# Six instead of four weight slots in the expert pass, and 24 modulation rows of the third layer summed in the first FFN

**Profile.** The page is one execution under the profiler, slowest core; times in us unless marked ns, Lnnn a source line. Parts: engine busy times, 40 slices in busy tenths (PEclk is TensorE's granted clock), DMA queues, the critical chain, the costliest instruction groups (busy, mean ns, idle before and its releaser), DMA issues.

```text
span 2903.8 us, 39304 instructions
## 1 busy us (share of the span) xinstructions
PE 2848.0 (98%) x16450; PEld 2308.5 (79%) x16450; DVE 942.8 (32%) x2168; ACT 516.1 (18%) x1019; POOL 93.7 (3%) x181
## 2 busy tenths in 40 slices
PE   7999999999899999999999999989999999999999
PEld 6789889878888388568738856778898897789888
DVE  2654332354311011111102103465255325643330
ACT  3331000323200000000000002232221023331210
POOL 0000110000000000000000000000001100000000
PEclk9999999999899999999999999999999999999999
DMA  8436765424299989979998995233366543233432
GB/s 366 182 145 225 267 249 223 162 104 172 105 426 425 393 323 423 398 316 409 413 384 329 424 391 230 110 116 116 145 226 248 221 189 118 91 114 146 176 126 95
DMA packets 71311, 705.72 MB, mean 243 GB/s; under 512 B 7904, under 2 KB 8160, under 8 KB 31584
## 3 DMA queue, kind: packets, MB, share of 16 engines
q1 hardware_dynamic: 45648, 610.40, 53.0%
q0 software_dynamic: 25488, 92.81, 8.5%
HBM read 702.13 MB, written 1.05 MB: 242 GB/s over the span
## 4 chain that ended last, share of the span: by engine, by line
PE 70%; DVE 2%; ACT 1%; issue 0%; DVEq 0%; ACTq 0%
PE psum L922 28%; PE psum L1150 14%; PE psum L1161 7%; PE psum L1190 7%; PE psum L1187 4%; PE psum L937 4%; PE psum L1121 1%; PE psum L986 1%; PE psum L1201 1%; PE psum L1072 1%; PE psum L946 1%; PE psum L1036 1%; PE psum L1138 1%; PE psum L978 0%; PE psum L993 0%; PE psum L1057 0%
## 5 line engine op out<-in xcount | busy, mean ns | idle before, releaser
L922 PE MATMUL psum<-hT,ring 128*128 128x256 f32 x4544 | 994.6, 380 | 0.0
L922 PEld LDWEIGHTS psum<-hT,ring 128*128 128x128 f32 x4544 | 859.9, 190 | 122.2 <-ACT work L1442 3.3
L1150 PE MATMUL psum<-work,ring 128*128 128x128 f32 x3584 | 409.8, 275 | 0.0
L1150 PEld LDWEIGHTS psum<-work,ring 128*128 128x128 f32 x3584 | 407.6, 193 | 1.7 <-issue 1.5
L922 PE MATMUL psum<-work,ring 128*128 128x256 f32 x1624 | 353.4, 379 | 0.0
L922 PEld LDWEIGHTS psum<-work,ring 128*128 128x128 f32 x1624 | 308.1, 190 | 42.5 <-ACT work L1311 0.7
L1161 PE MATMUL psum<-ring,work 128*64 128x256 f32 x1792 | 205.7, 382 | 0.0
L1190 PE MATMUL psum<-ring,work 128*128 128x512 f32 x448 | 200.7, 599 | 0.0
L1190 PEld LDWEIGHTS psum<-ring,work 128*128 128x128 f32 x448 | 82.5, 190 | 115.2 <-issue 115.2
L1161 PEld LDWEIGHTS psum<-ring,work 128*64 128x64 f32 x1792 | 123.7, 137 | 63.4
L2100 DVE CUSTOM_DVE_ANT_0 mod_in<-mod_in,c_rows,cols 128x1024 f32<-128x1024 f32 x128 | 160.1, 1278 | 41.8 <-DMA mod_in<-in_mods 41.8
(11 more groups left out here) (228 smaller groups left out, 1917.0 us busy)
## 6 DMA issues: line engine op xcount, KB each, us to landing
ring<-in_m SPq DMA_DIRECT2D x112, 2048.0 KB, 11.2
ring<-in_m SPq DMA_DIRECT2D x64, 1792.0 KB, 9.3
ring<-in_w_in SPq DMA_DIRECT2D x46, 2048.0 KB, 8.2
mod_in<-in_mods POOLq DMA_DIRECT2D x176, 512.0 KB, 6.9
ring<-in_up SPq DMA_DIRECT2D x22, 2048.0 KB, 8.0
ring<-in_f SPq DMA_DIRECT2D x11, 2048.0 KB, 8.3
ring<-in_down SPq DMA_DIRECT2D x16, 1408.0 KB, 6.7
ring<-in_w_o SPq DMA_DIRECT2D x8, 2048.0 KB, 8.2
```

The costliest lines, as they stand in the source:

```text
L922: last = mm(gbank(it["bank"])[:, j, :], wt[:, k, col0 + j * P:col0 + (j + 1) * P], rhs[:, k0 + k, :], start=(n == 0), stop=(n == total - 1))
L1150: last = mm(o[:, j * P:(j + 1) * P], wt[:, k, j * P:(j + 1) * P], picked[0][:, k, :], start=(k == 0), stop=(k == DK - 1))
```

**Starting point.**

| | before |
|---|---|
| median of 3 runs | 2903.25 us (2899.6 to 2904.4) |
| profiled execution, its own time | 2905.51 us |
| span of the profile | 2903.8 us |
| TensorE matmul (PE) busy | 2848.0 us, 98% |
| VectorE (DVE) busy | 942.8 us, 32% |
| ScalarE (ACT) busy | 516.1 us, 18% |
| moved by DMA | 705.72 MB, mean 243 GB/s |

**Task.**

```python
# first_block, layers l = 0, 1
cs = jax.nn.silu(c)
ada = cs @ ada_w[l] + ada_b[l]
sh1, sc1, g1, sh2, sc2, g2 = jnp.split(ada[:, None, :], ADA_CHUNKS, axis=-1)
h = (rmsnorm(x, norm_mix_g[l]) * (1.0 + sc1) + sh1).astype(dt)
x = x + g1 * token_mixer(h, l, ...)
h = (rmsnorm(x, norm_ffn_g[l]) * (1.0 + sc2) + sh2).astype(dt)
f = swiglu(h, ffn_w1, ffn_w3, ffn_w2) if l == 0 else moe_swiglu(h, moe_router, moe_w1, moe_w3, moe_w2)
x = x + g2 * f

def swiglu(h, w1, w3, w2):
    return (jax.nn.silu(h @ w1) * (h @ w3)) @ w2

# moe_swiglu: the two best of eight experts for every token, weighted by a softmax
out = jnp.zeros_like(t)
for e in range(N_EXPERTS):
    out = out + comb[:, e:e + 1] * swiglu(t, w1[e], w3[e], w2[e])

# second_block, layers l = 0, 1 (the third and the fourth)
mod = jax.nn.silu(c_2) @ w_mod[l] + b_mod[l]
sh1, sc1, g1, sh2, sc2, g2 = jnp.split(mod, 6, axis=-1)
```

**Change tried.** Three things. The first 24 modulation columns of the third layer are loaded and summed in the first FFN, with their own row of activated `c_2` (`second_rows`): 12 more in the up projection, 2 more columns of the third layer and 4 more of the second after the first down unit, 10 of the third instead of 4 of the second after the second down unit. The expert pass sums the other 24, 6 in each pair, at every other step. The ring of the expert pass has six slots; the two new ones lie in work space. The rest of the diff renames banks and steps (`bank_at`, `pair_steps`) and, with all wide experts left at 128 tokens, leaves the expert arithmetic and its order on TensorE as it was.

```diff
-ROUND_MODS = 12
+ROUND_MODS = 6
+EARLY_MODS = 24
+ROUND_RING = 6
...
-            plan.extend(spread(items, adas(0, 40, 48) + adas(1, 0, 28)))
+            plan.extend(spread(items, adas(0, 40, 48) + adas(1, 0, 28) + adas(2, 0, 12)))
             downs = down_units("f2", (), 22, "hid", lambda i: evac("resid", l, 40, 2 * i), last, True)
-            slots = {0: adas(1, 28, 32), 1: adas(1, 32, 36)}
+            slots = {0: adas(1, 28, 36) + adas(2, 12, 14), 1: adas(2, 14, EARLY_MODS)}
             mid = leave("a1m", downs[:3], downs[3:], 6, slots, 2, 1, "a1_mix_g", 0, "a")
...
+        blocks = [ring[:, i, :] for i in range(RING)] + [work[:, off + i * SLOT:off + (i + 1) * SLOT]
+                                                         for i in range(ROUND_RING - RING)]
+        second_rows = work[:, WN - D:WN]
...
+                sp.dma_start(second_rows, arrays["c_rows"][1:2].to_broadcast([P, D])).then_inc(
+                    inputs_loaded, w.step(of="inputs", by=16))
...
-                                slot = g % RING
+                                slot = g % ROUND_RING
...
-                                if g >= RING:
-                                    sp.wait_ge(tensor_round, r.at("r_used", g - RING))
+                                if g >= ROUND_RING:
+                                    sp.wait_ge(tensor_round, r.at("r_used", g - ROUND_RING))
...
-                                sp.dma_start(ring[:, slot, 0:width], src).then_inc(
+                                sp.dma_start(blocks[slot][:, 0:width], src).then_inc(
...
+                        A(second_rows, second_rows, ACT.Silu).then_inc(scalar_done, w.step(("silu_second",)))
...
-                    if i >= FE_U - ROUND_MODS:
-                        ada_column(q * ROUND_MODS + i - (FE_U - ROUND_MODS))
+                    if kind == "n" and i % 2 and i // 2 < ROUND_MODS:
+                        ada_column(i // 2)
...
+                early = l == 2
+                need(("silu_second",) if early else ("silu_rows", l // 2))
                 dve.wait_ge(mod_loaded[n % MODS], w.at("mod_in", n))
-                V.tensor_tensor_reduce(out=buf, in0=buf, in1=c_rows[:, :], scale=1.0,
+                V.tensor_tensor_reduce(out=buf, in0=buf, in1=second_rows if early else c_rows[:, :],
```

More of the change, by code:

```diff
@@ L31 @@
 EXPERT_CHUNKS = FE_U + 8
-PAIR_BANKS = 2 * FE_U + 12
 PAIR_CHUNKS = 2 * EXPERT_CHUNKS
@@ L615, in all_of, with pair_steps, bank_numbers, put @@
         return self.n * whole + whole
+def pair_steps(q):
+    return [(kind, i) for i in range(FE_U) for kind in "wn"]
+def bank_numbers():
+    at, n = {}, 0
+    def put(*key):
+        nonlocal n
+        at[key] = n
+        n += 1
+    for q in range(PAIRS):
+        for kind, i in pair_steps(q):
+            put(q, kind, i)
+        for half in range(2):
+            for kind in "wn":
+                put(q, "down_" + kind, half)
+        for kind in "wn":
+            for u in range(4):
+                put(q, "back_" + kind, u)
+    return at
 def build(nc, arrays, out, book, ccols, ccons):
@@ L621, in build @@
     plan = make_plan()
+    bank_at = bank_numbers()
     with ExitStack() as ctx:
@@ L697, in build @@
         off += 3 * T
-        hid_s = region(off, 2, P)
-        off += 2 * P
+        hid_s = [region(off, 2, P), region(off + 2 * P, 2, P)]
+        off += 4 * P
         hid_e = [region(off, D_FE // P, P), region(off + D_FE, D_FE // P, 64)]
+        hid_flat = work[:, off:off + D_FE]
         off += D_FE + D_FE // 2
@@ L709, in build @@
         route = work[:, off + 608:off + 640].rearrange("p (f k) -> p f k", k=8)
-        assert off >= hb + 2560 and off + 640 <= WN
+        assert off >= hb + 2560
+        off += 640
+        blocks = [ring[:, i, :] for i in range(RING)] + [work[:, off + i * SLOT:off + (i + 1) * SLOT]
+                                                         for i in range(ROUND_RING - RING)]
+        assert off + (ROUND_RING - RING) * SLOT <= WN
+        second_rows = work[:, WN - D:WN]
+        assert WN - D >= tmp1 + 2048 + 1536
         order = sb("order", [P, 8], I32)
@@ L792, in build @@
         rounds = {"round_PE": tensor_round, "round_ACT": scalar_round, "round_DVE": vector_round}
-        round_loaded = [sem(f"round_slot{i}_loaded") for i in range(RING)]
+        round_loaded = [sem(f"round_slot{i}_loaded") for i in range(ROUND_RING)]
         round_mod_loaded = [sem(f"round_mod{i}_loaded") for i in range(MODS)]
@@ L1130, in gather, with block, wide @@
                 last.then_inc(tensor_round, r.step(("r_weights", q)))
+            def block(r, g):
+                pe.wait_ge(round_loaded[g % ROUND_RING], r.at("r_loaded", g))
+                return blocks[g % ROUND_RING]
             def up(r, q):
[L1134 to L1142, removed]
+                def wide(i):
+                    g, b = q * PAIR_CHUNKS + 2 * i, bank_at[q, "w", i]
                     o = bank_of(r, b)
-                    pe.wait_ge(round_loaded[g % RING], r.at("r_loaded", g))
-                    wt = ring[:, g % RING, :].rearrange("p (k n) -> p k n", n=512)
+                    wt = block(r, g).rearrange("p (k n) -> p k n", n=512)
                     for j in range(4):
@@ L1152, in up, with narrow @@
                     last.then_inc(tensor_round, r.step(("r_bank", b), ("r_used", g)))
-                    g, b = g + 1, b + 1
+                def narrow(i):
+                    g, b = q * PAIR_CHUNKS + 2 * i + 1, bank_at[q, "n", i]
                     o = bank_of(r, b)
-                    pe.wait_ge(round_loaded[g % RING], r.at("r_loaded", g))
-                    wt = ring[:, g % RING, :].rearrange("p (k n) -> p k n", n=512)
+                    wt = block(r, g).rearrange("p (k n) -> p k n", n=512)
                     for k in range(DK):
@@ L1163, in up, with turn @@
                     last.then_inc(tensor_round, r.step(("r_bank", b), ("r_used", g)))
-                    if i:
-                        turn(i - 1)
-                turn(FE_U - 1)
+                def turn(kind, i):
+                    n = "wn".index(kind)
+                    pe.wait_ge(vector_round, r.at("r_evac", bank_at[q, kind, i]))
+                    if i >= 2:
+                        pe.wait_ge(scalar_round, r.at("r_hid", q, kind, i - 2))
+                    nc.tensor.transpose(sbank(3 * n + i % 2)[:, 0:P], hid_s[n][:, i % 2, :], con("ident")).then_inc(
+                        tensor_round, r.step(("r_turn", q, kind, i)))
+                for kind, i in pair_steps(q):
+                    if kind == "n":
+                        narrow(i)
+                    else:
+                        wide(i)
+                    if i and kind == "n":
+                        turn(kind, i - 1)
+                turn("n", FE_U - 1)
             def down(r, q):
                 for half in range(2):
-                    banks = [q * PAIR_BANKS + 2 * (FE_U + half) + n for n in range(2)]
+                    banks = [bank_at[q, "down_" + kind, half] for kind in "wn"]
                     outs = [bank_of(r, b) for b in banks]
@@ L1174, in down @@
                             g = q * PAIR_CHUNKS + 2 * (FE_U + 4 * half + kg) + n
-                            pe.wait_ge(round_loaded[g % RING], r.at("r_loaded", g))
-                            wt = ring[:, g % RING, 0:7 * 512].rearrange("p (k n) -> p k n", n=512)
+                            wt = block(r, g)[:, 0:7 * 512].rearrange("p (k n) -> p k n", n=512)
                             for k in range(7):
@@ L1179, in down @@
                                 if half == 0 and (k == 0 or f == 26):
-                                    i = FE_U - 1 if f == 26 else min(FE_U - 2, (f + 6) // 2)
+                                    to = 28 if f == 26 else min(26, f + 7)
                                     if n:
-                                        pe.wait_ge(scalar_round, r.at("r_hid", q, i))
+                                        pe.wait_ge(scalar_round, r.at("r_hid", q, "n", (to - 1) // 2))
                                     else:
-                                        pe.wait_ge(vector_round, r.at("r_evac", q * PAIR_BANKS + 2 * i))
+                                        pe.wait_ge(vector_round, r.at("r_evac", bank_at[q, "w", (to - 1) // 2]))
                                 if n:
@@ L1195, in scatter @@
                 for n in range(2):
+                    rows = P
                     for u in range(4):
-                        b = q * PAIR_BANKS + 2 * FE_U + 4 + 4 * n + u
+                        b = bank_at[q, "back_" + "wn"[n], u]
                         o = bank_of(r, b)
-                        pe.wait_ge(scalar_round, r.at("r_evac", q * PAIR_BANKS + 2 * (FE_U + u // 2) + n))
+                        pe.wait_ge(scalar_round, r.at("r_evac", bank_at[q, "down_" + "wn"[n], u // 2]))
                         for j in range(2):
-                            last = mm(o[:, j * T:(j + 1) * T], y_e[n][:, (2 * u + j) * P:(2 * u + j + 1) * P], back[n],
```

(64 more changed lines are left out.)

**After the run.** New time over old: 1.0054, so slower.

The changed kernel takes 2918.87 us (2916.81 to 2919.32, 5 runs) against 2903.07 us (5 runs): a ratio of 1.0054, interval 1.0039 to 1.0069. It is 15.8 us slower. The profiled execution took 2919.22 us, its span is 2917.5 us, 13.7 more than before. The two profiled executions also differ where the change does little or nothing, by -2.3 us in the first 50 us of the kernel and by 1.5 and -1.0 us further on, so the medians carry the size and the traces the place.

A forecast was written before the change was run, and what follows sets the result against it. The prediction took TensorE to bound the kernel nearly throughout. From 2903.3 us it added 18 for the stall in the first FFN and subtracted 2 for the expert pass: 2919 us, range 2902 to 2934.

The forecast's parts named there:

- The expert pass: Expert pass: TensorE already fed by four slots; 24 fewer rows and two more slots allowed 2 us of saving.
- The pace: First FFN's down part: three rows in flight, estimated 2.6 to 3.3 us per row, 26 to 33 us per group.
- its own 57 less 38 us: First FFN's down part: third addition after twenty rows, 20 x 2.8 + 1 = 57 us against 38, about 18 late.
- From lateness to stall: End of first FFN: next norm's sums and last down tile need the third addition, so TensorE loses 18 us.
- The way to the other side: Expert pass held by transfers: 12.6 MB less saves up to 30 us, FFN stall costs 18, about 2891 us; faster 0.10.

**Why the prediction was right.**

It forecast slower at 2919 us; measured were 2918.87, against 2903.07 before. The direction, the place and the kind of wait are right. That the size agrees to the microsecond is luck: errors of several microseconds in its steps nearly cancel, and with only the ring set back to four slots, the same ten rows in the same places, the stall was 12.1 us instead of 14.8.

**The main cause.** The change puts ten modulation rows behind each of the first two units of the first FFN's down projection, ahead of the next residual addition, where four stood. VectorE takes them in order, only three rows can be in flight, and a row takes 2.9 to 3.0 us where its sum takes 1.2. A group of ten therefore takes 29 to 30 us, while TensorE finishes a down unit in 19.0 us. The third addition comes 22.7 us late, the next layer's norm needs it, and TensorE, which is busy 98% of the time, stands idle for 14.8 us. With the rows taken back and the rest of the change kept, the kernel took 2900.94 us; with 12 of the rows loaded at an eighth of their length (their columns then hold other values), all sums kept, 2901.08 us.

**The pace, right in kind and a little low.** The prediction estimated 2.8 us a row in its sum, 26 to 33 us a group, from two waits of 7.38 and 6.62 us in the trace before. Measured: 28.8 and 30.3 us, of which 33.8 us in all are waits for transfers and 2 x 12.1 the sums. It had the second addition 9 us late and the third 18; they came 10.6 and 22.7 us late. Of the 4.7 us that are missing, 3.0 are the pace and 0.7 the additions between the groups; 1.0 is its arithmetic, for its own 57 less 38 us are 19.

**From lateness to stall: the step that failed.** The prediction took the third addition's lateness as the time that TensorE loses, and wrote that the last down tile needs this addition. Its first half didn't: TensorE did that half (10.0 us) while the addition was still missing, and so 7.9 of the 22.7 us were hidden: idle 14.8 us. And it left out that TensorE comes back from the idle time at a granted clock of 0.52, so that 24 matmuls took 5.1 us instead of 2.7. Lost in all: 17.4 us, where it said 18. So the lateness was 4.7 us too small, 7.9 us were not taken off and 2.4 us not put on.

**The expert pass: the size right, the reason not.** The prediction allowed 2 us for fewer rows and more slots, since matmuls there ran at 114.3 ns with TensorE busy 99.5% of the time. The pass went from 997.8 to 995.9 us, at 114.3 ns again. But with four slots in place of six it took 996.6 us and with all rows back 996.3, beside 995.9 to 996.5 in five traces with rows and slots as changed: neither has an effect that can be told from this spread. What all these traces share is a wait at the end of each pair's up projection that is 0.34 us shorter, 1.4 us in four pairs: ScalarE applies an activation there 0.34 us sooner, because the change puts it ahead of a copy. The prediction overlooked that reordering. The traces show it; no run takes it back alone.

**The way to the other side fell.** The prediction's strongest rival was an expert pass held by its 418 GB/s, where 12.6 MB less would have saved up to 30 us. With the rows taken back to the pass it was 0.4 us longer, not 30.

**Not the move, but the place.** With the same 24 rows moved, and the 12 extra ones of the down part put one at a time behind earlier units of the second layer's mixer, the kernel took 2900.51 us. Put two at a time behind the mixer's output projections, whose units last 3.5 us, 2914.53 us, with VectorE late there instead. With 16 rows behind each down unit, 2943.01 us in a single run.

**Transfers.** A row of 0.5 MB landed 3.4 us after its issue at best and 6.4 us in the median of the 20 rows of the two groups. The longest, 13.1 to 13.5 us, were two rows issued at 494.4 and 495.9 us, behind two weight blocks of 2 MB that the finished second down unit had let in at 491.4 us. In the run with 16 rows a group, 12 rows with no weights beside them landed in 3.5 to 4.8 us. The Trainium skill, "DMA: Bandwidth & Descriptors", section "Anatomy of one DMA — SWDGE (gpsimd) path", gives, in us, some 2.0 plus the bytes over 436e3 for a transfer that GpSimd issues; by that, an estimate, 3.2 us for such a row. The trace agrees with that at its best case of 3.4 us, and its median is twice as long. The Trainium skill, on the same page, section "Issuing engines are not separate DMA queues", says that transfers of all issuing engines run on the same 16 DMA engines and interleave. The quicker pace with few weights beside the rows (2.2 us a row instead of 2.9, in the run with 16 rows a group) fits that.

**What to carry to other kernels.**

Before work goes onto an "idle" engine, look at what stands behind it in that engine's order, and divide the time between two such points by the pace of the work: here the pace of a loaded row was that of its transfers with three buffers (2.9 to 3.0 us), not the duration of its instruction (1.2 us). A share of busy time (VectorE 32%) says nothing about it: here 12 extra rows cost 17 us in one place and nothing in another. And lateness is not yet loss: subtract what the waiting engine can do in the meantime, and add what it needs to come back to full clock.

**What the runs showed of the hardware that I had not expected.**

Behind 14.8 us of idle time TensorE's matmuls ran at a granted clock of 0.52, near its lower level of 1.2 GHz; 24 of them took 5.1 us instead of 2.7, and the 25 us after them had 1.00 again. A row of 0.5 MB took from 3.4 to 13.5 us to land: longest right behind two weight blocks, and 3.5 to 4.8 us with no weights beside it.
